# Low halves of weight panels: GpSimd's share ends with the mixer's own panels

### Which function is being tuned?

```python
x = x + 0.5 * swiglu(rms_norm(x, ffn1_norm), ffn1_w_gate, ffn1_w_up, ffn1_w_down)       # D_FF = 2816
proj = rms_norm(x, mix_norm) @ w_in                                                  # 1024 -> 9320
z, xbc, dt, q, k, v, q_idx, k_idx, w_idx, g_ssm, g_att = split(proj)
y_ssm = mamba2_branch(z, xbc, dt, ...)        # conv, SiLU, chunked scan, grouped norm; width 2048
y_att = dsa_branch(q, k, v, q_idx, k_idx, w_idx)   # top-128 keys, 16 heads; width 1024
merged = sigmoid(g_ssm) * (y_ssm @ w_branch_ssm) + sigmoid(g_att) * (y_att @ w_branch_attn)
x = x + merged @ w_out
x = x + 0.5 * swiglu(rms_norm(x, ffn2_norm), ffn2_w_gate, ffn2_w_up, ffn2_w_down)
out = rms_norm(x, final_norm)
```

### What was edited?

`lo_on_pool` gives a panel's low half to GpSimd only between panel `TOK0 + 12` and the first panel of the SSM branch's output, there with the same rule as before (two in three). From panel 150 on it gives none. Before, GpSimd had every third one there: 150, 153, ..., 171 (eight) and 176, 179, ..., 239 (22 in the second SwiGLU block). These 30 subtractions are now VectorE's. Nothing else changes: the same 240 loads, the same high halves on the same engines, the same matmuls, the same rings.

```diff
 def lo_on_pool(p):
 
-    return p >= TOK0 + 12 and (p % 3 != 1 if p < PANEL[("ssm", 0, 0)] else p % 3 == (2 if p >= FFN2 else 0))
+    return TOK0 + 12 <= p < PANEL[("ssm", 0, 0)] and p % 3 != 1
```

### What did one profiled run look like?

How to read it: one execution, slowest core, us unless ns; L and a number is a source line. 1 busy time by engine, 2 the same in 40 slices (tenths; PEclk the granted TensorE clock), 3 DMA queues, 4 the chain that set the end, 5 groups by cost and what they waited for, 6 DMA issues and landing times.

```text
span 888.8 us, 9580 instructions; the slowest of 8 cores (881.0 to 888.8 us)
## 1 busy us (share of the span) xinstructions
PE 800.9 (90%) x3560; PEld 637.4 (72%) x3560; DVE 543.4 (61%) x587; ACT 410.1 (46%) x539; POOL 325.3 (37%) x211
## 2 busy tenths in 40 slices
PE   3999999999999999999989679899899787787776
PEld 2788888888888888888768558687787665566555
DVE  3643333333333333248589997886576767899994
ACT  4532222222222222234276556675686556566552
POOL 3122222222221000005345665662675644455561
PEclk8899999999999999999989989979999988899986
DMA  8232222222222322333434353443349797889700
GB/s 239 76 124 92 93 93 95 94 95 95 92 86 90 106 90 86 100 116 101 163 119 155 116 180 119 164 143 119 94 145 302 211 327 246 285 302 295 278 1 13
DMA packets 35806, 127.54 MB, mean 144 GB/s; under 512 B 4192, under 2 KB 4512, under 8 KB 35760
## 3 DMA queue, kind: packets, MB, share of 16 engines
q1 hardware_dynamic: 35424, 126.80, 43.5%
q0 software_dynamic: 192, 0.11, 0.2%
q10 hardware_dynamic: 144, 0.02, 0.0%
HBM read 126.64 MB, written 0.26 MB: 143 GB/s over the span
## 4 chain that ended last, share of the span: by engine, by line
PE 56%; DVE 29%; issue 7%; ACT 5%; DMA 2%; SPq 0%; POOL 0%; DVEq 0%; ACTq 0%
PE bank L1402 16%; PE bank L1404 16%; PE bank L1403 16%; DVE wL L998 9%; DVE yc L1033 4%; DVE wH L995 3%; DVE hS L1091 2%; ACT wH L723 2%; DVE yc L1034 2%; DMA raw<-w 2%; PE bank L1554 2%; DVE score L1019 1%; DVE top L1018 1%; PE bank L1425 1%; PE bank L1426 1%
## 5 line engine op out<-in xcount | busy, mean ns | idle before, releaser
L998 DVE TENSOR_TENSOR wL<-raw,wH 128x1024 fp32r<-128x1024 f32 (+2 forms) x163 | 231.7, 1437 | 180.3 <-ACT wH L723 179.3
L590 POOL TENSOR_TENSOR wL<-raw,wH 128x1024 fp32r<-128x1024 f32 x77 | 204.2, 2656 | 190.3 <-ACT wH L723 190.3
L723 ACT ACTIVATE wH<-raw 128x1024 fp32r<-128x1024 f32 (+2 forms) x229 | 231.2, 1038 | 85.0 <-PE bank L1404 63.0
L1402 PE MATMUL bank<-aH,wH 128*128 128x512 f32 (+1 forms) x568 | 231.4, 407 | 20.6 <-DVE wL L998 10.6
L1403 PE MATMUL bank<-aL,wH 128*128 128x512 f32 (+1 forms) x568 | 225.3, 397 | 0.0
L1404 PE MATMUL bank<-aH,wL 128*128 128x512 f32 (+1 forms) x568 | 225.0, 396 | 0.0
L1402 PEld LDWEIGHTS bank<-aH,wH 128*128 128x128 f32 x568 | 110.3, 194 | 50.9 <-DVE wL L998 10.6
L1403 PEld LDWEIGHTS bank<-aL,wH 128*128 128x128 f32 x568 | 110.5, 194 | 26.3 <-issue 2.4
L1404 PEld LDWEIGHTS bank<-aH,wL 128*128 128x128 f32 x568 | 110.3, 194 | 25.2
L639 POOL TENSOR_TENSOR hid<-gate_a,up_s 128x512 f32<-128x512 f32 x22 | 28.4, 1292 | 188.5 <-DVE up_s L1004 160.2
L1425 PE MATMUL bank<-wH,aS 128*128 128x512 f32 x176 | 76.2, 433 | 8.6 <-DVE aS L1347 3.9
(11 more groups left out here) (257 smaller groups left out, 1011.4 us busy)
## 6 DMA issues: line engine op xcount, KB each, us to landing
raw<-w SPq DMA_DIRECT2D x221, 512.0 KB, 4.7
raw<-w SPq DMA_DIRECT2D x16, 448.0 KB, 3.3
xT<-xT_in SPq DMA_DIRECT2D x4, 512.0 KB, 10.7
raw<-w SPq DMA_DIRECT2D x2, 444.0 KB, 3.0
raw<-w SPq DMA_DIRECT2D x1, 296.0 KB, 3.1
outT<-xsk SPq DMA_DIRECT2D x2, 128.0 KB, 1.8
convc<-convc POOLq DMA_DIRECT2D x1, 60.0 KB, 7.8
gains<-gains ACTq DMA_DIRECT2D x1, 16.0 KB, 6.3
```

Of the source, the lines that this page charges most:

```text
L590: gp.tensor_tensor(wL[SPLIT_OF[p]][:, 0:WIDTH[p]], raw[SLOT_OF[p]][:, 0:WIDTH[p]], wH[SPLIT_OF[p]][:, 0:WIDTH[p]].bitcast(F32), ALU.subtra ...
L723: A(wH[SPLIT_OF[p]][:, 0:WIDTH[p]], raw[SLOT_OF[p]][:, 0:WIDTH[p]], ACT.Copy).then_inc(hi_act, 1)
L998: V.tensor_tensor(wL[SPLIT_OF[p]][:, 0:WIDTH[p]], raw[SLOT_OF[p]][:, 0:WIDTH[p]], wH[SPLIT_OF[p]][:, 0:WIDTH[p]].bitcast(F32), ALU.subtrac ...
L1402: mm(out, h, rh(b), start=first and b == 0, stop=False)
```

### How long did it take before?

| | |
|---|---|
| median of 3 runs, slowest core | 890.83 us (889.93 to 937.74) |
| span of the profiled execution, slowest core (core 0) | 888.8 us |
| spans of all cores | 881.0 to 888.8 us |
| mean granted TensorE clock, cores | 0.944 to 0.962 |
| busy: TensorE, VectorE, ScalarE, GpSimd | 90%, 61%, 46%, 37% of the span |
| low halves on VectorE | 163, 231.7 us busy, mean 1437 ns |
| low halves on GpSimd | 77, 204.2 us busy, mean 2656 ns |
| chain that ended last | TensorE 56%, VectorE 29%, issue 7%, ScalarE 5% |

### What was predicted before the run?

VectorE, partly waiting for GpSimd, was taken as the limit from 780 us; before that, a chain of waits. Gains 10.1 + 3.8 + 16.4 + 1 - 1 = 30.3 us gave 860 us, own range 853 to 867, eight-in-ten 852 to 871.

### Faster or slower?

The edit saved 3.6% of the run time.

| | median us | range | ratio to before, 95% interval |
|---|---|---|---|
| before (4 runs beside it) | 890.78 | 889.93 to 937.74 | |
| changed | 858.74 | 856.74 to 860.37 | 0.964 (0.9621 to 0.9659) |

32.0 us shorter, 3.6%. The forecast was 860. Now and then an execution of any of these kernels runs in a slower state, as the one of 937.74 us did, and the ratios leave such executions out. The profiled execution's slowest core is core 3 now (857.0 us; all cores 850.9 to 857.0), against core 0 before (888.8). Up to the place where the two programs part, core 3 of the one is 0.25 us behind core 0 of the other, so their times can be compared to within that.

What follows compares the result with a forecast made beforehand.

Steps and rivals of the forecast that it cites:

- Busy VectorE time is waiting for GpSimd: Late stretch: VectorE and GpSimd take turns for whole instructions; a GpSimd low half holds 2.33 us, VectorE's own takes 1.14.
- Steady part: Eight second-block units from 788.60 to 869.01 us: each falls from 10.05 to 8.0 us, saving 16.4 us.
- Start of the block: Second block's start, 769.11 to 788.60 us: 19.5 us becomes 15.7, saving 3.8 us.
- The mixer's end: From the SSM branch's output to `up2`, 695 to 769 us: 10.1 us saved, between bounds of 5 and 15.
- The walk: Wait-by-wait tracing of 695 to 769 us: state product about 3.6 us earlier, then gains of 2.4, 1.9 and 2.2.
- The end: Behind 869.01 us: one more VectorE low half of 1.14 replaces a wait of 2.2, gaining 1 us.
- The lower clock: Allowance of 1 us off the whole gain, because TensorE fits a steady unit by only 1 us.
- What TensorE waits: Steady units of the second block: TensorE's idle time falls from about 3 us to 1 us a unit.
- TensorE did not take over: Rival, chance 0.15: TensorE limits the second block; at clock 0.8 a unit takes 8.8 us, total time 868 us.
- The loads did not either: Rival, chance 0.07: weight loads become the limit after 700 us; at 280 GB/s the total time is 868 us.
- The waits were not VectorE's own: Rival, chance 0.06: long `hS` and CAST have another cause than GpSimd and stay; slower, total time 921 us.
- The gain was not lost in the queue: Rival, chance 0.06: queue order in the last block and high-half waits at the mixer's end leave under 15 us; 880.

Runs made afterwards that it cites:

- e3: Changed kernel plus two useless, chained two-input GpSimd subtractions of 512 elements at each of its 22 old second-block places; 894.57 us.
- e10: Changed kernel plus two useless GpSimd subtractions per old second-block place, without a semaphore between them and on different tensors; 906.19 us.
- e4: Changed kernel plus four useless GpSimd memsets of 512 elements, which read no SBUF, at each of the 22 old second-block places; 860.22 us.
- e5: Changed kernel, but GpSimd keeps half of its second-block low halves (one panel in six, eleven in all); 869.27 us.
- e2: Kernel before, with only the eight low halves of panels 150 to 171 moved to VectorE; 880.99 us, ratio 0.9908.
- e9: Changed kernel plus two useless GpSimd multiplications by a constant, one SBUF input each, per old second-block place; 877.73 us.
- e6: Changed kernel with the mixer's 47 low halves also taken from GpSimd, so it makes none; 855.29 us, ratio 0.9592.

### Why was the prediction right, and where it was off?

The measured time is 1.3 us from the forecast, and the mechanism is the one that it named. Most terms of the sum came out within 0.6 us; one was an allowance that was not needed, and the first leg of the mixer's end came out partly by luck.

- **Busy VectorE time is waiting for GpSimd.** Shown: the waits leave with GpSimd's reads (`hS` 0.28, CAST 0.68), come back with useless reads that nobody waits for (e3, e10), and don't with writes (e4). The rule of the Trainium skill that was quoted ("SBUF — State Buffer", "Who interferes with whom") has exactly this split: a two-input VectorE instruction contends with a GpSimd instruction that reads SBUF and not with one that only writes. e3 and e4 agree (+36 us, +1.5 us). The other passage of the Trainium skill that the prediction used ("Perfetto Trace Analysis", "Optimizing Scalar/DVE Operations") allows relieving a saturated VectorE by GpSimd and adds that it might not help. It does not help here: each low half given away costs 2.07 and spares 1.14 (e5).
- **Steady part.** Forecast 16.4 by units of 8.0. Measured 80.41 - 64.34 = 16.1; the units at full pace are 7.94, but the first of the eight took 8.78, with short waits for high halves (0.35 and 0.31 us) in it. A turn of GpSimd cost VectorE 2.2 us in the units before ((10.05 - 7.94) / 2 + 1.14), where the prediction read 2.33; its sum for the units did not use that figure.
- **Start of the block.** Forecast 3.8. From 758.37 to 773.92 are 15.55 against 19.49: 3.9.
- **The mixer's end.** Forecast 10.1, measured 769.11 - 758.37 = 10.7. The walk had the state product 3.6 earlier; it starts 2.8 earlier (717.78 against 720.55), but takes 2.79 and not 4.50 us, since TensorE's granted clock was 1.00 there (720 to 724 us) and 0.57 in the kernel before, where it had stood idle for 1.80 us ahead of the product. The walk had not foreseen these 1.7 us; that they made up for the late start is luck. `yS` was to be 6.0 earlier and is 6.7, `mg` 7.9 and is 8.6, from 739.13 and 747.97: the legs behind the product came out as worked out (2.2, 2.0 and 2.1 against 2.4, 1.9 and 2.2). e2, this part alone, gains 9.4.
- **The end.** Forecast 1, measured 19.79 - 18.74 = 1.05 behind the last L1356.
- **The lower clock.** I took 1 us off for it. It did not come: 1.00 from 780 to 820 us. With it and the mixer's end the spans' difference of 31.8 against 30.3 is explained.
- **What TensorE waits.** Said: 1 us a unit; it waits 0.40 and 0.17 for low halves, with the full clock.
- **Two readings that do not hold as written.** "Up to 700 us TensorE is full" rests on 640 to 700 alone; from 480 to 640 it is idle 20 us, at a granted clock of 0.91 (first row below). The forecast did not use it. And "L1356, with one input in PSUM, shows no such wait" has nothing to stand on in the rows given, as no L1356 there runs beside a GpSimd instruction. It is right all the same: one at 782.10 does, and takes 0.29, while the CAST behind it takes 1.58 and ends 0.55 us behind GpSimd.

```profile
480.00:640.00 160.00, 140.13 (x665) 111.52 (x664) 130.85 (x158) 100.42 (x135) 96.22 (x50) 0.91 0.41 136
...
780.55 2.79 POOL L590 TENSOR_TENSOR wL<-raw,wH 128x1024 fp32r<-128x1024 f32 x1 [4.03 <-ACT wH L723]
782.10 0.29 DVE L1356 TENSOR_TENSOR sqacc<-bank,Dn 128x128 f32<-128x128 f32 x1 [1.03 <-ACT Dn L971]
782.31 1.58 DVE L995 CAST wH<-raw 128x1024 fp32r<-128x1024 f32 x1
```

- **The rivals.** TensorE did not take over (full clock). The loads did not either: they run at 1.00 share from 700 us on, but no high half waited for one, and the last is issued at 812.6 instead of 838.1 (forecast: some 20 earlier), 27 us ahead of the last high half. The waits were not VectorE's own. The gain was not lost in the queue: the longer wait and the added low half at the mixer's end put the first convolution 2.7 us back (forecast 2.1), L1034 gave 2.0 of that back, and the rest was gone by the next convolution.

Three expectations behind the prediction missed. e3 was set at 905 with 2.4 us for two chained subtractions; they cost 1.6. e9 was set at 885 or more with 0.8 us an instruction; one with a single input costs 0.43. And e6 was set 8 us under the changed kernel and gave 4 to 6. Its expectation had TensorE idle some 25 us from 480 to 640; on core 3 of the changed kernel it is 20.7.

### What carries over to other kernels?

When VectorE is full, look whether instructions of one shape have two durations, and whether the long ones end with GpSimd's. If so, the busy share hides waiting, and work given to GpSimd is priced by what it holds up (2.07 us here) against what VectorE would need for it (1.14), even when GpSimd itself is idle half the time. Work that only writes (a memset) can stay on GpSimd beside two-input subtractions; beside a CAST of 128x1024 it cost up to 0.4 us each time (e4). By the rows of L1280 and L1356, work that reads SBUF would be better placed where VectorE reads PSUM; no run here tried to move it there.

### What did the runs show of the hardware that I had not expected?

- A GpSimd instruction of 512 elements costs a full VectorE 0.81 us with two SBUF inputs and 0.43 with one (e3, e9); two in direct succession cost 2.1 and chained by a semaphore 1.6 (e10, e3, on different tensors).
- A memset of GpSimd, which reads nothing, is held up by a CAST of VectorE (0.53 to 1.06 us) as a CAST is by a memset (0.68 to 1.09), while a two-input subtraction beside the same memsets keeps its 1.22 us (e4). What it costs depends on when the two start: 0.03 us a CAST in the steady units.
